# Attention probabilities: the scaling and the transposition folded into one product with a diagonal matrix

### What does this kernel compute?

```python
s_win = jnp.einsum('bhrqd,bhrkcd->bhrqkc', qg, k_band).astype(jnp.float32) + bias[None]
s_win = jnp.where(col_ok[:, None, :], s_win, NEG_INF)
s_ctx = jnp.einsum('bhrqd,bhjd->bhrqj', qg, k_ctx).astype(jnp.float32)
...
s = jnp.concatenate([s_win.reshape(b_, h_, rows, GRID_W, n_win), s_ctx], axis=-1)
p = jax.nn.softmax(s, axis=-1).astype(v.dtype)
...
o = (jnp.einsum('bhrqkc,bhrkcd->bhrqd', p_win, v_band)
     + jnp.einsum('bhrqj,bhjd->bhrqd', p_ctx, v_ctx))
```

### Which lines change?

DVE no longer scales the probabilities. It scales the identity matrix instead: a diagonal matrix of the inverse sums, 128x128 in float32, is written to `weights`, one of four buffers that lie over `junk`. PE no longer transposes. It multiplies: the stationary operand stays the tile of `pr`, now unscaled, and the moving operand is the diagonal in place of the identity, so that the product is the transposed and scaled tile. The instruction is an ordinary product and no longer a transposition.

```diff
+        junk_at = -(-nc.sbuf_base // 32) * 32
         junk = sb("junk", [P, D], BF16)
+        weights = nc.alloc_sbuf_tensor_at("weights", [P, 4, P], F32, offset=junk_at)
...
                             pe.wait_ge(s_scl, C["scl"].next())
                             for t in range(width(b) // P):
-                                mm = pe.transpose(turned(b, t * P, (t + 1) * P), pr[:, b % 4, t * P:(t + 1) * P],
-                                                  ident[:, :])
+                                mm = pe.matmul(turned(b, t * P, (t + 1) * P), pr[:, b % 4, t * P:(t + 1) * P],
+                                               weights[:, b % 4, :], start=True, stop=True)
...
                             dve.wait_ge(s_dve, C["dve"].at(1 - b % 2))
-                            w = width(b)
-                            mark(dve.tensor_scalar(pr[:, b % 4, 0:w], pr[:, b % 4, 0:w], stat[:, b % 8, 3:4], None,
+                            mark(dve.tensor_scalar(weights[:, b % 4, :], ident[:, :], stat[:, b % 8, 3:4], None,
                                                    ALU.mult), "scl")
```

### Where does the old version spend its time?

How to read it: one execution, slowest core, us unless ns; L and a number is a source line. 1 busy time by engine, 2 the same in 40 slices (tenths; PEclk the granted TensorE clock), 3 DMA queues, 4 the chain that set the end, 5 groups by cost and what they waited for, 6 DMA issues and landing times.

```text
span 2615.5 us, 46071 instructions
## 1 busy us (share of the span) xinstructions
PE 2588.3 (99%) x18038; PEld 2546.6 (97%) x18038; DVE 2039.8 (78%) x3855; ACT 1088.0 (42%) x1954; POOL 0.2 (0%) x4
## 2 busy tenths in 40 slices
PE   8999999999999999999999999999999999999998
PEld 7999999988999999999999999999999999999997
DVE  6787986877665888798689888777776668987877
ACT  5245253545221624525352534535442235253453
POOL 0000000000000000000000000000000000000000
PEclk9999999999999999999999999999999999999998
DMA  7333422322433132342223242222323322324321
GB/s 294 133 110 121 154 96 97 121 82 87 146 117 108 65 129 97 108 149 80 98 103 115 89 153 105 96 98 109 116 97 121 120 82 96 113 97 145 113 97 57
DMA packets 61674, 295.36 MB, mean 113 GB/s; under 512 B 6992, under 2 KB 15440, under 8 KB 37968
## 3 DMA queue, kind: packets, MB, share of 16 engines
q1 hardware_dynamic: 35280, 211.09, 22.4%
q10 hardware_dynamic: 26240, 82.22, 8.9%
HBM read 289.62 MB, written 6.82 MB: 113 GB/s over the span
## 4 chain that ended last, share of the span: by engine, by line
PE 96%; DVE 2%; ACT 1%; DMA 1%; issue 0%; SPq 0%; ACTq 0%; DVEq 0%
PE psum L845 10%; PE psum L850 10%; PE psum L849 10%; PE psum L555 5%; PE psum L557 5%; PE psum L558 5%; PE psum L600 4%; PE psum L603 4%; PE psum L604 4%; PE psum L1146 3%; PE psum L1148 3%; PE psum L1149 3%; PE psum L704 2%; PE psum L709 2%; PE psum L708 2%; PE psum L723 1%
## 5 line engine op out<-in xcount | busy, mean ns | idle before, releaser
L850 PE MATMUL psum<-Th,w_lo 128*128 128x320 f32 x1024 | 316.4, 309 | 0.0
L845 PE MATMUL psum<-Th,w_hi 128*128 128x320 f32 x1024 | 316.3, 309 | 0.0
L849 PE MATMUL psum<-Tl,w_hi 128*128 128x320 f32 x1024 | 316.1, 309 | 0.0
L1207 ACT ACTIVATE w_hi<-w_raw 128x2048 fp32r<-128x2048 f32 x96 | 183.5, 1911 | 252.5 <-DVE acc L1813 117.7
L555 PE MATMUL psum<-Hh,w_hi 128*128 128x320 f32 x896 | 277.1, 309 | 0.8 <-DVE w_lo L1730 0.5
L558 PE MATMUL psum<-Hh,w_lo 128*128 128x320 f32 x896 | 276.7, 309 | 0.0
L557 PE MATMUL psum<-Hl,w_hi 128*128 128x320 f32 x896 | 276.6, 309 | 0.0
L1730 DVE TENSOR_TENSOR w_lo<-w_raw,w_hi 128x2048 fp32r<-128x2048 f32 x96 | 219.7, 2288 | 65.1 <-ACT w_hi L1207 64.6
L845 PE MATMUL psum<-Uh,w_hi 128*128 128x320 f32 x768 | 237.5, 309 | 0.0
L849 PE MATMUL psum<-Ul,w_hi 128*128 128x320 f32 x768 | 237.2, 309 | 0.0
L850 PE MATMUL psum<-Uh,w_lo 128*128 128x320 f32 x768 | 236.6, 308 | 0.0
(11 more groups left out here) (351 smaller groups left out, 7159.2 us busy)
## 6 DMA issues: line engine op xcount, KB each, us to landing
w_raw<-in_wstream SPq DMA_DIRECT2D x184, 1024.0 KB, 4.8
ada_w<-in_ada ACTq DMA_DIRECT2D x145, 512.0 KB, 3.4
first_w<-in_ada_first SPq DMA_DIRECT2D x8, 512.0 KB, 11.3
first_w<-in_ada SPq DMA_DIRECT2D x7, 512.0 KB, 15.2
gath<-in_rpb SPq DMA_DIRECT2D x16, 192.0 KB, 5.0
G<-gath ACTq DMA_DIRECT2D x4, 768.0 KB, 4.8
X<-in_xT SPq DMA_DIRECT2D x8, 320.0 KB, 15.6
yT<-X SPq DMA_DIRECT2D x8, 192.0 KB, 1.9
```

The costliest lines, as they stand in the source:

```text
L845: m1 = pe.matmul(out, hi[:, k, :], rh, start=(start and k == 0), stop=False, skip_group_check=not start)
L849: pe.matmul(out, hi[:, k, :], rl, start=False, stop=False, skip_group_check=not start)
L850: mm = pe.matmul(out, lo[:, k, :], rh, start=False, stop=(k == 3), skip_group_check=not start)
L1207: act.activation(hi, w_raw[:, r, :, :], ACT.Copy).then_inc(s_whi, 1)
```

### What were the times without the change?

| | |
|---|---|
| median of 3 runs | 2619.82 us (2618.11 to 2620.25) |
| the profiled execution | 2617.24 us, of which the instructions span 2615.5 us |
| PE busy | 2588.3 us, 99% of the span |
| DVE, ACT busy | 2039.8 us (78%), 1088.0 us (42%) |
| granted PE clock | full in the four attention stretches |

### Did it help?

Slower: a run takes 0.84% more time than it did.

The changed kernel takes 2641.93 us (median of 4 runs, 2639.91 to 2643.14) against 2618.97 us for the kernel before, measured beside it (median of 4, 2617.71 to 2620.25). The ratio is 1.0084, 95% interval 1.0071 to 1.0096, or 22 us (19 to 25) more; the medians differ by 23.0 us. The forecast was 20.1 us more and 2639.9 us, with a range of 2636 to 2646.

The account below looks back on a forecast made before the run. PE was taken to bound the kernel, attentions included. Longer product groups add 24.2 us in four attentions, covered waits take off 4.1, DVE's relief counts nothing: 20.1 us on the 2619.8 us median gives 2639.9 us, range 2636 to 2646.

Parts of the forecast that it names:

- What bounds the kernel: Whole program and four attentions: PE sets the pace, busy 183.01 of 185.66 us in the attentions.
- What DVE is spared: Attentions: 64 scalings shrink from 384 to 128 columns, 9.5 us of DVE, costed at nothing since PE never waits for it.
- Two records: PE in the attentions: each float32 product has two records and two loads, a transposition one; 416 records instead of 208.
- The price of a record: New product in the attentions: 0.107 us per record, scaled by columns from L567, so 0.21 us per product against 0.11.
- the first load: Front of each group of products: the exposed load lasts 191 ns against a transposition's 141, adding 0.05 us per group.
- The growth of a group: Attentions: a group of six transpositions turned into products grows by 0.69 us, a group of two by 0.26 us.
- The upper bound of 0.12 us a record: Attentions: records spaced like L1041 to L1044, 0.12 us apart, would add 25.6 us, giving 2645.4 us.
- The cover: Attentions: longer groups run while existing PE waits run out, taking 1.03 us off each attention, 4.1 us in four.
- All three waits: PE waits behind transposition groups in steps 5, 9 and 10 of an attention: 0.28, 0.65 and 0.10 us, all to go.
- The product at 0.43 us: Rival, attentions: loads not hidden, so a product costs 0.43 us, not 0.21; 64 us more, 2684 us; 4 in 100.
- The one-record rival: Attentions: the product is one record like the transposition, and the shorter scaling decides; 2619 us, not slower; 3 in 100.
- Nothing of PE's work was hidden: Judges the rival that unseen waits hide about half of PE's extra work, 2630 us; 3 in 100.

Follow-up runs that it names:

- The DVE part alone: Changed kernel with the diagonal written but PE transposing as before, division by the sums left out: 2618.79 us against 2619.91, ratio 0.9997.
- the PE part alone: DVE scales the probabilities as before; PE multiplies them with the identity as an ordinary product instead of transposing: 2639.48 us, ratio 1.0074 against the kernel before.
- the one-record product: Changed kernel with the exponentials and the diagonal rounded to fp32r, giving 208 records: 2621.36 us, ratio 1.0007 against the kernel before.
- the second doubling: Changed kernel with each product issued a second time into the same place: 2686.23 us, ratio 1.0252 against the kernel before.

### Why was the prediction right?

**What bounds the kernel.** PE, in the attentions too. The DVE part alone changed nothing.

**What DVE is spared.** Put at 9.5 us and at nothing for the time. It is 8.3 us in the attentions: a scaling of the diagonal takes 281 ns in the median, not the 267 that I took from the shortest. The worth of nothing is shown. The scaling's line after:

```profile
L2335 DVE TENSOR_SCALAR weights<-ident,stat x80: 267/281/290, 533.2 to 1953.1; 128x128 f32<-128x128 f32 x80
```

**Two records.** The trace has 416, and the PE part alone gives the whole loss. That the second record and not the kind of product makes most of it is shown by the transposition issued twice (18.7 of 21.5 us) and by the one-record product (1.6 us).

**The price of a record.** This term was too small. Taken from L567 by columns, 0.107 us; measured 0.112. L567 passes 320 columns for each load, and its records stand 0.27 us apart, so a load that needs 0.112 us is hidden there with room to spare; at 128 columns the load is the longer of the two. What was wrong in it is that I scaled a row with a long pass to a short one, and did not ask what would bound it there. The nearer row was among those read all the same: the load of an ordinary full tile, 191 ns against a transposition's 141. I used it for the first load alone, where it gave 0.05 us, as measured: 1.361 - 0.630 = 0.73 us more for a group of six is 6 x 0.112 + 0.05 + 5 x 0.002. The growth of a group was put at 0.69 and that of the attentions at 20.1 us; 0.73 and 21.5 it is. The upper bound of 0.12 us a record held it. The rest of the 23.0 us between the medians lies outside the attentions and within the spread of the runs.

**The cover.** All three waits went, as worked out: 0.28, 0.65 and 0.10 us in an attention. That they are gone because the group runs meanwhile is borne out by the second doubling, which found none left and paid the full price (46.5 us for 416 records, where the first 208 cost 21.5).

**The rivals.** The product at 0.43 us did not come: 0.22 us, two records. The rule of the Trainium skill in TensorE: Matmul & The Clock Gate, section Terms, that the transposing mode is four times faster for float32, does not hold here: the ratio is two, 0.22 us to 0.11. The same page of the Trainium skill, section LDWEIGHTS (loading the stationary operand), has a load take as many cycles of 1.2 GHz as it has columns; by that, an estimate, it is 107 ns for 128. The trace agrees within 0.005 us with its distance of 0.112 us. The one-record rival was built with fp32r operands, and gained nothing from the shorter scaling. Nothing of PE's work was hidden beyond the three waits.

No kernel here beats the one before. What is left to gain in its attentions are the three waits, 4 x 1.03 us, which is under what a measurement of this kernel can tell; I did not try to.

### What carries over to other kernels?

Count the records before moving work into a product: an ordinary float32 product has two where a float32 transposition has one, and in a stretch where PE is dense each costs its full distance, however much it spares an engine that nobody waits for. Price a small product from a row of that width, and look at its load as well as its pass; scaling a wide one hides the load. And look behind the stretched work for waits that it will cover: here they took 4 of 25.6 us off the bill.

### What was not expected of the hardware?

With a full stationary tile the load holds the records of an ordinary float32 product 0.112 us apart, and with half a tile 0.109 us is left. So cutting the moving side in half gains nothing, and cutting the stationary side almost nothing.

The executions differ by up to 3.7 us ahead of the first attention. PE's timeline in the opening, before and after (three rows each; the last is the first product behind the fourth L767 group):

```profile
25.88 0.31 PE L780 MATMUL psum<-Uh,w_lo 128*128 128x320 f32 x1
26.03 0.31 PE L776 MATMUL psum<-Uh,w_hi 128*128 128x320 f32 x1
...
32.58 0.38 PE L776 MATMUL psum<-Uh,w_hi 128*128 128x320 f32 x1 [0.49 <-issue]
```
```profile
27.47 0.47 PE L782 MATMUL psum<-Uh,w_lo 128*128 128x320 f32 x1
27.73 0.47 PE L778 MATMUL psum<-Uh,w_hi 128*128 128x320 f32 x1
...
36.25 0.38 PE L778 MATMUL psum<-Uh,w_hi 128*128 128x320 f32 x1 [0.49 <-issue]
```

By the last row the second is 3.67 us behind, so the whole 3.7 us arises here. The same products stand 0.15 us apart in one and 0.26 in the other. That is near the ratio of PE's two clock levels (2.4 and 1.2 GHz), though the granted clock of the stretch from 16 to 33 us reads 0.90 before and 1.00 after:

```profile
16.00:33.00 17.00, 13.14 (x125) 10.38 (x120) 10.12 (x19) 13.46 (x24) 0.00 (x0) 0.90 1.03 406
```
```profile
16.00:33.00 17.00, 14.42 (x103) 10.73 (x99) 9.45 (x16) 10.03 (x16) 0.00 (x0) 1.00 1.03 406
```

In the trace of the kernel after, the record of the clock begins only 32 us into the span (before: at 17.5 us), and a stretch ahead of it reads 1.00 without having been recorded. So I go by the distance of the products there. Why one execution stays at the lower level longer was not tested.
